# S5 mixer of a two-layer encoder trunk: operand roles exchanged in the output matmuls of the scan, with the matching turn

**Trace summary.** The page is one execution under the profiler, slowest core; times in us unless marked ns, Lnnn a source line. Parts: engine busy times, 40 slices in busy tenths (PEclk is TensorE's granted clock), DMA queues, the critical chain, the costliest instruction groups (busy, mean ns, idle before and its releaser), DMA issues.

```text
span 1090.1 us, 18745 instructions
## 1 busy us (share of the span) xinstructions
PE 1062.7 (97%) x7607; PEld 968.1 (89%) x7607; DVE 765.4 (70%) x890; ACT 605.9 (56%) x818; POOL 249.7 (23%) x257
## 2 busy tenths in 40 slices
PE   6999999899999999999999999999999999999996
PEld 6999999888899888888988888888998888888896
DVE  5787757968957777756786767566555777676565
ACT  6576555542255555545665555454677555555443
POOL 7999989520001000001120000011011200000021
PEclk9999999999999999999999999999999999999999
DMA  9556554432155666565555665555433456566551
GB/s 234 174 175 192 177 168 139 147 124 75 44 188 170 191 182 204 178 193 190 177 176 175 195 190 182 193 191 189 154 117 127 145 167 191 175 194 191 188 188 70
DMA packets 179677, 183.10 MB, mean 168 GB/s; under 512 B 16128, under 2 KB 173456, under 8 KB 179600
## 3 DMA queue, kind: packets, MB, share of 16 engines
q1 hardware_dynamic: 179456, 181.99, 53.9%
q10 hardware_dynamic: 144, 0.04, 0.0%
HBM read 180.95 MB, written 1.05 MB: 167 GB/s over the span
## 4 chain that ended last, share of the span: by engine, by line
PE 71%; DVE 5%; issue 1%; ACT 1%; DMA 0%; POOL 0%; POOLq 0%; DVEq 0%; ACTq 0%
PE acc L1862 33%; PE acc L1864 17%; PE bank L1515 3%; PE bank L1516 2%; PE bank L1517 2%; PE acc L1515 2%; PE acc L1516 1%; PE acc L1517 1%; DVE w_lo L1033 1%; PE acc L1752 1%; PE bank L1695 1%; DVE op_both L1046 1%; ACT w_hi L662 0%; PE misc L1648 0%; PE acc L1648 0%
## 5 line engine op out<-in xcount | busy, mean ns | idle before, releaser
L1033 DVE TENSOR_TENSOR w_lo<-raw,w_hi 128x1024 fp32r<-128x1024 f32 x346 | 447.7, 1304 | 201.1 <-ACT w_hi L662 199.7
L662 ACT ACTIVATE w_hi<-raw 128x1024 fp32r<-128x1024 f32 x346 | 356.3, 1039 | 209.6 <-PE acc L1864 83.7
L1862 PE MATMUL acc<-op_both,w_hi 128*128 128x512 f32 x1056 | 372.9, 397 | 1.8 <-DVE op_both L1046 1.5
L1864 PE MATMUL acc<-op_both,w_lo 128*128 128x256 f32 x1056 | 296.2, 281 | 0.0
L1862 PEld LDWEIGHTS acc<-op_both,w_hi 128*128 128x128 f32 x1056 | 198.1, 188 | 50.5 <-DVE op_both L1046 2.3
L1864 PEld LDWEIGHTS acc<-op_both,w_lo 128*128 128x128 f32 x1056 | 199.5, 189 | 0.0
L1862 PE MATMUL acc<-g_all,w_hi 128*128 128x512 f32 x528 | 183.2, 392 | 0.0
L1515 PE MATMUL bank<-op_both,w_hi 128*128 128x256 f32 x576 | 168.3, 292 | 5.2 <-DVE w_lo L1033 3.7
L1516 PE MATMUL bank<-op_both,w_lo 128*128 128x256 f32 x576 | 162.8, 283 | 0.0
L1517 PE MATMUL bank<-op_both,w_hi 128*128 128x256 f32 x576 | 162.7, 282 | 0.0
L480 POOL TENSOR_TENSOR square_sum<-squares 128x512 f32<-128x512 f32 x9 | 13.3, 1474 | 609.9 <-issue 609.2
(11 more groups left out here) (321 smaller groups left out, 1625.1 us busy)
## 6 DMA issues: line engine op xcount, KB each, us to landing
raw<-in_ffn_w_dram SPq DMA_DIRECT2D x258, 512.0 KB, 4.3
raw<-in_sb_w_qkv_dram SPq DMA_DIRECT2D x24, 512.0 KB, 3.5
raw<-in_s_w_glu_dram SPq DMA_DIRECT2D x16, 512.0 KB, 3.5
raw<-in_ple_gate_dram SPq DMA_DIRECT2D x16, 512.0 KB, 3.5
raw<-in_s_w_in_dram SPq DMA_DIRECT2D x8, 512.0 KB, 3.7
raw<-in_sb_w_o_dram SPq DMA_DIRECT2D x8, 512.0 KB, 3.4
raw<-in_ffn_w_dram SPq DMA_DIRECT2D x12, 256.0 KB, 3.1
raw<-in_ple_proj_dram SPq DMA_DIRECT2D x4, 512.0 KB, 3.5
```

Of the source, the lines that this page charges most:

```text
L662: act.activation(w_hi[:, slot, 0:width], raw[:, slot, 0:width], ACT.Copy).then_inc(hi_done, 1)
L1033: dve.tensor_tensor(w_lo[:, slot, 0:width], raw[:, slot, 0:width], w_hi[:, slot, 0:width].bitcast(F32), ALU.subtract).then_inc(lo_done, 1)
L1862: pe.matmul(pairs[h][:, m].rearrange("p i t -> p (i t)"), wh, x.rearrange("p i t -> p (i t)"), start=first, stop=False, skip_group_check=True)
L1864: return pe.matmul(pairs[h][:, m, 0, :], wl, x[:, 0, :], start=False, stop=last, skip_group_check=True)
```

**Timings so far.**

| | before |
|---|---|
| median of 3 runs | 1089.74 us (1089.59 to 1091.79) |
| profiled execution: time, span | 1091.79 us, 1090.1 us |
| TensorE (PE) busy | 1062.7 us, 97% |
| VectorE (DVE) busy | 765.4 us, 70% |
| ScalarE (ACT) busy | 605.9 us, 56% |
| GpSimd (POOL) busy | 249.7 us, 23% |
| DMA queue q1 | 53.9% of 16 engines' span |

**Reference program.**

```python
u = h @ w_in
ug = u.reshape(bsz, seq_len, S5_GROUPS, S5_GROUP)          # 64 groups of 16
# abar, bbar from a_re, a_im, log_dt, b_re, b_im: complex, per group and state (64 states)
_, _, s_re, s_im = lax.associative_scan(_s5_combine, (a_seq_re, a_seq_im, bu_re, bu_im), axis=1)
y = (jnp.einsum('blgp,ghp->blgh', s_re, c_re)
     - jnp.einsum('blgp,ghp->blgh', s_im, c_im))
y = y.reshape(bsz, seq_len, D_MODEL) + d_skip * u
z = jax.nn.gelu(y)
z_out, z_gate = jnp.split(z @ w_glu, 2, axis=-1)
return z_out * jax.nn.sigmoid(z_gate)
```

**Change tried.**

`step_out` and `state_out` exchange their operands: the weights (128 columns) are stationary, and the runs are moving (64 columns in `step_out`, 63 in `state_out`, which leaves out the first run). Each product fills 128 partitions and 64 columns of the bank, in as many matmuls as before. The shift by one run is now in the slices of `state_out`, so VectorE writes the states without a shift and clears nothing. The bank now holds (frame of the run, feature) in partitions, and `turn` becomes 16 matmuls with 32 columns of the identity stationary and 2 x 64 columns moving, each for one quarter of the output partitions; before, it was 16 matmuls of 64x64 with the data stationary and the identity moving.

```diff
-                s_re, s_im = (squares[:, i].rearrange("p a t -> p (a t)").rearrange("p (q c) -> p q c", c=NC) for i in range(2))
-
-                def ending(x):
-                    return x.rearrange("p (q c) -> p q c", c=NC)[:, :, 0:NC - 1]
+                s_re, s_im = (squares[:, i].rearrange("p a t -> p (a t)") for i in range(2))
...
-                    else:
-                        for s in (s_re, s_im):
-                            dve.memset(s[:, :, 0:1], 0.0)
-                    dve.tensor_tensor(s_re[:, :, 1:NC], ending(A), ending(C), ALU.subtract).then_inc(state_re, 1)
+                    dve.tensor_tensor(s_re, A, C, ALU.subtract).then_inc(state_re, 1)
...
-                    dve.tensor_tensor(s_im[:, :, 1:NC], ending(A), ending(C), ALU.add).then_inc(state_im, 1)
+                    dve.tensor_tensor(s_im, A, C, ALU.add).then_inc(state_im, 1)
...
-                    for i in range(4):
-                        for h in range(2):
-                            qq = QG * g + block_of(i, h)
-                            pe.matmul(y_part(g, i, h), u_steps[:, qq, :], within[qq // 16][:, qq % 16, :].rearrange("p (t f) -> p t f", t=TAU),
-                                      start=i == 0, stop=False, skip_group_check=True)
+                    for q in range(QG):
+                        qq = QG * g + q
+                        pe.matmul(y_bank[g][:, NC * q:NC * q + NC], within[qq // 16][:, qq % 16, :], u_steps[:, qq, :],
+                                  start=q == 0, stop=False, skip_group_check=True)
...
-                    for i in range(4):
-                        for h in range(2):
-                            q = block_of(i, h)
-                            w = w_state_out[:, part, QG * g + q, 1:TAU + 1].rearrange("p t e h -> p t (e h)")
-                            mm = pe.matmul(y_part(g, i, h), states[:, NC * q:NC * q + NC], w, start=False, stop=part == 1,
-                                           skip_group_check=True)
+                    for q in range(QG):
+                        w = w_state_out[:, part, QG * g + q, 1:TAU + 1].rearrange("p t e h -> p (t e h)")
+                        mm = pe.matmul(y_bank[g][:, NC * q + 1:NC * q + NC], w, states[:, NC * q:NC * q + NC - 1], start=False,
+                                       stop=part == 1, skip_group_check=True)
...
-                    z = square_sum.rearrange("p a t -> p (a t)").rearrange("p (k t f) -> p k t f", k=2, t=TAU)
+                    z = square_sum.rearrange("p a t -> p (a t)").rearrange("p (k j c) -> p k j c", k=2, c=NC)
                     o = y_bank[g][:, 0:512].rearrange("p (k c t) -> p k c t", k=2, t=TAU)
-                    for k in range(2):
+                    for d in range(TAU):
                         for tau in range(TAU):
-                            for h in range(2):
-                                r = slice(NC * h, NC * h + NC)
-                                mm = pe.matmul(o[r, k, :, tau], z[r, k, tau, :], ident[r, r], start=True, stop=True,
-                                               skip_group_check=True)
+                            quad = (tau + d) % 4
+                            q = slice(32 * quad, 32 * quad + 32)
+                            mm = pe.matmul(o[q, :, :, tau], ident[:, 32 * tau:32 * tau + 32], z[:, :, quad, :], start=True,
+                                           stop=True, skip_group_check=True)
```

More of the change, by code:

```diff
@@ L1650, in state_in @@
                         mm.then_inc(s_in_done, 1)
[L1652 to L1657, removed]
                 def step_out(g):
```

**After the run.** New time over old: 1.0069, so slower.

| | before | after |
|---|---|---|
| median of 5 runs | 1090.25 us (1089.59 to 1094.14) | 1099.71 us (1095.77 to 1100.39) |
| profiled execution: time, span | 1091.79 us, 1090.1 us | 1099.01 us, 1097.3 us |
| PE busy | 1062.7 us, 97% | 1072.6 us, 98% |
| DVE busy | 765.4 us | 765.0 us |

The kernel became slower: the ratio after to before, over all executions that were compared, is 1.0069, with a 95% interval of 1.0051 to 1.0088, or about 7.5 us (0.0069 x 1090 us). The two medians in the table differ by 9.5 us, since the executions of either kernel scatter by over 4 us. The median lies within the range of the forecast of 1100.1 us, but one of its terms was wrong by more than its whole size.

A forecast was written before the change was run, and what follows sets the result against it. TensorE was taken to set the pace, so added work is paid nearly in full: +8.5 us products, +3.5 us turn, less 1.6 us hidden, +10.4 us on 1089.74 us gives 1100.1 us, range 1097.0 to 1102.5 us.

The forecast's parts named there:

- The rival that was named: In `step_out` and `state_out`: product time follows the halved moving columns, 12 batches save 0.51 us each, 1087.1 us; chance of faster 0.03.
- the price of the new turn: In `turn`: 1.98 us, as `spread` takes, against 1.10 us for the old turn; 0.88 us four times, +3.5 us.
- the products' term: In `step_out` and `state_out`: each batch of 8 goes from 1.02 to 1.73 us, 12 batches, +8.5 us.
- The hidden part: On TensorE after the turn of batch 1: 1.6 us of 3.0 us added work fills the wait, -1.6 us.

The follow-up runs named there:

- run 16: Not a label of a run: in "both run 16 matmuls", "run" is a verb; `spread` and the new turn each consist of 16 matmuls.

**Why the prediction was right: the exchange of operands pays a full-width weight load per product.**

**Main cause, forecast rightly.** The median went from 1090.25 to 1099.71 us (ratio over all executions 1.0069) because the new output products take 1.73 us for eight where the old ones took 1.02 us, in a stretch where TensorE has next to nothing to wait for. With the old turn put back and only the exchanged operands left, the kernel was 1.0073 times the time of before: the exchange is the slowdown. The prediction took 1.73 us from `state_in`, which already runs this form, and expected +8.5 us for 12 batches of eight.

**The mechanism, shown by runs.** Two things made the old form cheap. Its products alternate between the two column halves of the array and overlap: in another order, with the same instructions, a batch takes 1.51 us. And its stationary operand is 64 columns wide; the new one has 128. The new form is bound by that width, not by what moves: with 32 runs moving for 64 a batch takes 1.70 us, with 64 weight columns for 128 it takes 1.07 us. With the 128 columns cut in two halves that alternate, it takes 1.08 us, and the kernel is back at 1.0016 times the time of before. That the width acts through the loads is read from their records, which the runs do not separate from the width of the outputs. The forms of `state_out`, before and then after (duration ns min/median/max):

```profile
L1682 PEld LDWEIGHTS stat<-w_state_out,squares x64: 132/137/137, 255.1 to 288.6; 128*64 128x64 f32 x64
```

```profile
L1666 PEld LDWEIGHTS stat<-squares,w_state_out x64: 186/192/192, 255.6 to 294.8; 128*128 128x128 f32 x64
```

The trace's 1.73 us are 16 records, 108 ns each. The Trainium skill, "TensorE: Matmul & The Clock Gate", section "LDWEIGHTS (loading the stationary operand)", puts a load at P / 1.2 ns for P columns; that is an estimate of 107 ns for 128 columns, and the 108 ns agree with it. For 64 columns it would be 53 ns, where the new products with half of the weight columns show 67 ns (1.07 us / 16), so there something beside the load counts too.

**The rival that was named, and why it fell.** The prediction's way to a faster kernel was that products follow their moving columns, which halve; it gave 1087.1 us. Halving the moving columns once more changed a batch by 0.03 us. The moving columns show only where products alternate between the halves: eight old ones with 128 moving columns took 1.02 us, and sixteen with 63 or 64 took 1.08 us, half as much for each.

**The step that failed: the price of the new turn.** The prediction priced the turn by `spread`, the matmuls that lay the inputs out for `state_in`, since both run 16 matmuls with 32 stationary and 128 moving columns. It added 0.88 us four times, +3.5 us. The new turn took 1.01 us, less than the old one's 1.08 us, so the term was -0.3 us. The shape was alike, the access pattern was not: `spread` reads its moving operand at every fourth fp32 element, the turn reads 64 in a row. With that stride put into the turn it took 1.97 us, and the time of the changed part of the mixer grew by 3.7 us. The forms of the two, in the kernel after, `spread` first, differ in duration with the same shape:

```profile
L1679 PE MATMUL bank<-scratch,ident x128: 392/408/430, 234.6 to 278.9; 128*32 128x128 f32 x128
```

```profile
L1692 PE MATMUL stat<-square_sum,ident x64: 272/273/297, 267.9 to 297.3; 128*32 128x128 f32 x64
```

The Trainium skill, "SBUF — State Buffer", section "Door 1: The DMA port swizzle (why `[64,N]` ≈ `[32,N]`)", says that SBUF has lines of 16 bytes and that each access that crosses to a new line pays a penalty. Four fp32 elements are 16 bytes, so `spread` takes a new line with each element; the 1.01 and 1.97 us agree with it. The same passage counts four fp32 elements as a stride that is free, and here a stride of four was not. No run tried another stride, so what is shown is the price of this one, not that the line is its cause.

**The size of the products' term.** On TensorE the 12 batches grew by 9.5 us, from 12.1 to 21.6 us, and not by 8.5: four of them follow matmuls with 32 stationary columns (three times `spread`, once the turn), where they take 0.2 us more than elsewhere. But the first product of the weight chunk behind a batch, 0.32 us before, is 0.17 us after; there are nine such places, about 1.3 us. The extra time has moved from behind the batches to their front. The net, about 8.2 us, is near the forecast term, though the parts were not forecast. The Trainium skill, "TensorEngine Tiling (Array Packing)", section "Key Properties", says that a change of tiling mode drains TensorE; the 0.15 and 0.2 us at changes between narrow tiles and full width agree with that. From the 32-column tiles of `spread` to the old 64-column products no such cost shows: they took 1.02 us there as elsewhere.

**The hidden part.** The forecast let 1.6 us of new work fill the one wait for VectorE. That held: the wait is gone after, and it is back at 1.6 us with the weights cut in halves.

**Why the total still came close.** The stretch from the spread of the means in the mixer to the first sum of the next FFN on VectorE holds all of the changed code. It grew by 6.05 us (111.26 to 117.31 us). That is what the parts give: 8.2 us of products, less 0.3 us for the turn and 1.6 us hidden. The sum forecast was 10.4 us, and the missed turn term is 3.8 us of the 4.4 us between them. The medians differ by more than the stretch does, and a part of that does not arise in the changed code: two FFN stages behind the mixer run at one of two paces each, 113.0 or 114.8 us for ten groups of the first and 99.8 or 101.8 us for nine groups of the second. The profiled execution of after took the longer time in both, that of before in the second only. With half of the runs moving in the new products, the stretch stayed at 117.30 us and both stages took the shorter time, and the span was 1094.2 us, 3.1 us below that of after. With half of the weight columns the stretch was as short as before, 111.21 us, and the first stage took the longer time. So a mixer of either length can meet either pace; whether the change makes the longer one more frequent is open. The forecast's closeness to 1099.71 us is therefore in part luck: a sum with the turn priced rightly would have been about 1096.3 us (1089.74 + 8.5 - 0.3 - 1.6), just below the stated range.

**What to carry to other kernels.**

Before you make the narrow operand of an fp32 product the moving one, look at what the other one costs as stationary: here 128 weight columns a product cost 1.73 us for eight, whether 32 or 64 columns moved. If a product must have a full-width stationary operand and few moving columns, try to cut it into two column halves and alternate them (1.08 us here, for twice the matmuls). And when you price a new matmul by one that the trace already shows, match the stride of the moving operand as well as the shapes: it made a factor of 1.95 between two forms that looked alike.

**What the runs showed of the hardware that was not expected.**

- The order of products alone, without a change of shape or count, moved a batch from 1.02 to 1.51 us and the kernel by a ratio of 1.0038.
- Sixteen matmuls of 64 weight columns in alternate halves took 1.08 us, and eight in one half 1.07 us.
- A turn with its moving operand at a stride of four fp32 elements took 1.97 us and wrote PSUM at that stride; `spread`, with the same moving stride, wrote 64 elements in a row and took 1.98 us.
- The FFN stage behind the mixer has two paces, 113.0 and 114.8 us for ten groups, with the same instructions, a granted clock of 1.00 and no wait of TensorE that would explain it. So has the FFN after it, 99.8 and 101.8 us for nine groups, and in the kernel before the first took the shorter and the second the longer time in one execution. What picks the pace is open; no run was made on it.
